# Attention half of an output projection moved from between the steps of a state scan into the pair loop ahead of it

### What is the reference?

```python
h = x
xn = rms_norm(h, norm1_w)
z = xn @ w_in
att = dsa_sparse_attention(q, k, v, iq, ik, iw)        # (512, 512)
rw = rwkv7_time_mix(r, kr, vr, wd, ad, gd, ...)        # (512, 512), 8 heads of 64
h = h + concatenate([att, rw], axis=-1) @ w_out        # (512, 1024) @ (1024, 1024)
h = h + moe_ffn(rms_norm(h, norm2_w), ...)

def step(S, inp):                                      # the state of each RWKV head
    sa = einsum("bhij,bhj->bhi", S, kk_t)
    S = S * w_t - sa * (kk_t * a_t) + v_t * k_t
    return S, einsum("bhij,bhj->bhi", S, r_t)
```

### Which lines change?

Two groups of the attention half now stand in each pair of the loop: one behind the products of level 2, one behind those of level 8 (`LEVELS[1]` and `LEVELS[3]`). They take banks of the ring, and VectorE adds each to the residual in its place in the loop. The groups behind the scan steps and their additions are gone, and the counts of the semaphore `h_ok` are lower by eight.

```diff
-def out_group(nc, m, g, ks):
+def out_group(nc, m, g, ks, to):
     t, half = g // 2, g % 2
     for k in ks:
-        mm = nc.tensor.matmul(out_bank(m, g)[:, :], m.xT[:, k, t * P:(t + 1) * P],
+        mm = nc.tensor.matmul(to[:, :], m.xT[:, k, t * P:(t + 1) * P],
                               m.wo[:, k, half * 512:(half + 1) * 512], start=(k == ks[0]), stop=(k == ks[-1]))
...
             made += [(("T", p, b, z), "dve") for z in range(2)]
+            made += [(("OA", 2 * p + i), "dve") for i in range(2) if LEVELS[2 * i + 1] == b]
...
                         end(mm)
+                    for i in range(2):
+                        if LEVELS[2 * i + 1] == b:
+                            if p + i == 0:
+                                pe.wait_ge(wo_in, 64)
+                            o = begin(("OA", 2 * p + i))
+                            end(out_group(nc, m, 2 * p + i, range(NP), o))
...
-            def out_attention(g):
-                if g == 0:
-                    pe.wait_ge(wo_in, 64)
-                if g >= 2:
-                    pe.wait_ge(h_ok, g - 1)
-                out_group(nc, m, g, range(NP)).then_inc(out_up, 1)
...
-                out_attention(c - 1)
             head_sums(NT - 1)
             spread_root(NT - 2)
-            out_attention(2 * NT - 1)
             head_squares(NT - 1)
...
                         if p < NP - 1 and 0 <= first + 2 + hh < 8:
                             vector_step(p + 1, first + 2 + hh)
+                    for i in range(2):
+                        if LEVELS[2 * i + 1] == b:
+                            key = ("OA", 2 * p + i)
+                            dve.wait_ge(up, n_up[key])
+                            hh = m.h3[:, p, i * 512:(i + 1) * 512]
+                            take(key, V.tensor_tensor(hh, hh, bk(key)[:, :], ALU.add))
...
-                if c >= 2:
-                    add_out(c - 2)
             invert(NT - 2)
             centre(NT - 1)
-            add_out(2 * NT - 2)
             finish(NT - 2)
             gated(NT - 1)
-            add_out(2 * NT - 1)
             invert(NT - 1)
```

More of the change, by code:

```diff
@@ L1148, in spread_root @@
                 mm.then_inc(spread_up, 1)
-            def out_attention(g):
-                if g == 0:
-                    pe.wait_ge(wo_in, 64)
-                if g >= 2:
-                    pe.wait_ge(h_ok, g - 1)
-                out_group(nc, m, g, range(NP)).then_inc(out_up, 1)
             def out_rwkv(t, half):
                 pe.wait_ge(mixed, t + 1)
-                pe.wait_ge(h_ok, 2 * NT + 2 * t + half - 1)
-                out_group(nc, m, 2 * t + half, range(NP, KD)).then_inc(out_up, 1)
+                if t >= 1:
+                    pe.wait_ge(h_ok, 2 * t + half - 1)
+                out_group(nc, m, 2 * t + half, range(NP, KD), out_bank(m, half)).then_inc(out_up, 1)
             def turn_h(t):
-                pe.wait_ge(h_ok, 2 * NT + 2 * (t + 1))
+                pe.wait_ge(h_ok, 2 * (t + 1))
                 if t >= 1:
@@ L1302, in norm_rows @@
             def norm_rows(t):
-                act.wait_ge(h_ok, 2 * NT + 2 * (t + 1))
+                act.wait_ge(h_ok, 2 * (t + 1))
                 C(m.xh3[:, t, :], m.h3[:, t, :], ACT.Square, accum_out=m.ss[:, t:t + 1]).then_inc(ss_ok, 1)
@@ L1477, in finish, with add_out @@
                 V.tensor_tensor(mix(t), mix(t), zr[:, 8:8 + NP, t * P:(t + 1) * P], ALU.add).then_inc(mixed, 1)
[L1479 to L1483, removed]
+            def add_out(g):
+                dve.wait_ge(out_up, g + 1)
                 hh = m.h3[:, g // 2, (g % 2) * 512:(g % 2 + 1) * 512]
@@ L1530, in _ @@
                     variance(t - 1)
-                add_out(2 * NT + 2 * t)
+                add_out(2 * t)
                 if t == 0:
@@ L1535, in _ @@
                     choose(t - 1)
-                add_out(2 * NT + 2 * t + 1)
+                add_out(2 * t + 1)
             variance(NT - 1)
```

### What did one profiled run look like?

How to read it: one execution, slowest core, us unless ns; L and a number is a source line. 1 busy time by engine, 2 the same in 40 slices (tenths; PEclk the granted TensorE clock), 3 DMA queues, 4 the chain that set the end, 5 groups by cost and what they waited for, 6 DMA issues and landing times. The chain is left out here.

```text
span 1674.7 us, 26843 instructions
## 1 busy us (share of the span) xinstructions
PE 1508.1 (90%) x10225; PEld 1004.8 (60%) x10225; DVE 999.1 (60%) x1330; ACT 667.9 (40%) x717; POOL 276.5 (17%) x242
## 2 busy tenths in 40 slices
PE   5999988799999639999999999999999999999991
PEld 4887765488865436646645645646646645656650
DVE  3379966755334386656656656656646746745744
ACT  3333434322211343544544544534534634634520
POOL 3001211311100100202202202202202202202110
PEclk8998989778799659999999999999999999999995
DMA  4221201100000258999999999999999999999986
GB/s 132 79 73 51 63 1 41 71 4 3 3 14 13 71 227 344 419 420 421 421 411 422 404 417 419 402 415 419 409 403 418 414 414 416 402 421 417 402 334 256
DMA packets 86196, 455.80 MB, mean 272 GB/s; under 512 B 13414, under 2 KB 27807, under 8 KB 36883
## 3 DMA queue, kind: packets, MB, share of 16 engines
q1 hardware_dynamic: 77808, 437.99, 64.6%
q0 software_dynamic: 7392, 16.79, 2.6%
q10 hardware_dynamic: 930, 0.10, 0.0%
HBM read 447.23 MB, written 16.78 MB: 277 GB/s over the span
## 5 line engine op out<-in xcount | busy, mean ns | idle before, releaser
L2133 DVE TENSOR_TENSOR weights_lo<-weights_raw,weights_hi 128x2048 fp32r<-128x2048 f32 x192 | 430.3, 2287 | 145.7 <-ACT weights_hi L2060 143.9
L2060 ACT ACTIVATE weights_hi<-weights_raw 128x2048 fp32r<-128x2048 f32 x192 | 357.7, 1905 | 43.3 <-DMA weights_raw<-in_exp_w_down 30.4
L1960 PE MATMUL bank<-weights_hi,gathered_parts 128*128 128x512 f32 x1024 | 256.8, 393 | 3.0 <-DVE gathered_parts L2140 3.0
L1980 PE MATMUL bank<-weights_raw,gathered_small 128*64 128x512 f32 x1024 | 230.3, 597 | 0.0
L1960 PEld LDWEIGHTS bank<-weights_hi,gathered_parts 128*128 128x128 f32 x1024 | 192.0, 189 | 52.2 <-issue 9.4
L1902 POOL TENSOR_TENSOR small<-small 128x1 f32<-128x1 f32 x48 | 59.0, 1229 | 822.8 <-DVE out_rows L2229 584.3
L1960 PE MATMUL bank<-weights_hi,activation_parts 128*128 128x512 f32 x512 | 138.5, 414 | 20.8 <-ACT weights_hi L2060 20.5
L1980 PEld LDWEIGHTS bank<-weights_raw,gathered_small 128*64 128x64 f32 x1024 | 69.2, 137 | 129.4 <-issue 125.6
L1960 PE MATMUL bank<-weights_lo,gathered_parts 128*128 128x512 f32 x512 | 137.4, 390 | 0.0
L1960 PEld LDWEIGHTS bank<-weights_hi,activation_parts 128*128 128x128 f32 x512 | 94.6, 194 | 54.2 <-ACT weights_hi L2060 28.9
L1980 PE MATMUL bank<-weights_raw,activation_small 128*64 128x512 f32 x512 | 120.4, 602 | 0.0
(11 more groups left out here) (417 smaller groups left out, 2253.8 us busy)
## 6 DMA issues: line engine op xcount, KB each, us to landing
weights_raw<-in_exp_w_gu SPq DMA_DIRECT2D x256, 1024.0 KB, 12.5
weights_raw<-in_exp_w_down SPq DMA_DIRECT2D x128, 1024.0 KB, 12.8
ring<-in_w_in SPq DMA_DIRECT2D x13, 1024.0 KB, 5.1
weights_raw<-y_rows SPq DMA_DIRECT2D x16, 512.0 KB, 10.2
w<-in_w_out SPq DMA_DIRECT2D x4, 1024.0 KB, 8.5
h<-in_x SPq DMA_DIRECT2D x4, 512.0 KB, 4.9
xn_rows<-xh SPq DMA_DIRECT2D x4, 512.0 KB, 2.6
out<-h SPq DMA_DIRECT2D x4, 512.0 KB, 5.8
```

Source lines behind the costliest of these rows:

```text
L1960: mm = MM(o[:, :], stationary, w[:, q, c0 + j * 512:c0 + (j + 1) * 512], start=first, stop=False)
L1980: mm = MM(o[SB * i:SB * (i + 1), :], stationary, w[:, 512 * i:512 * (i + 1)], start=first, stop=False)
L2060: C(w_hi[:, s % 4, :], raw8[:, j, :], ACT.Copy).then_inc(hi_ok, 1)
L2133: V.tensor_tensor(w_lo[:, s % 4, :], raw8[:, j, :], w_hi[:, s % 4, :].bitcast(F32), ALU.subtract).then_inc(lo_ok, 1)
```

### How fast was the old version?

| what | value |
|---|---|
| median of three runs | 1671.19 us (1667.14 to 1673.6) |
| profiled execution, its own time | 1676.49 us |
| span of the profile | 1674.7 us |
| TensorE busy in the span | 1508.1 us (90%) |
| VectorE busy in the span | 999.1 us (60%) |
| second pair (360.70 to 397.81 us) | 37.11 us, granted clock 0.86 |
| third pair's first 37.09 us (397.81 to 434.90 us) | granted clock 0.68 |
| scan with the attention half (473.10 to 521.00 us) | 47.90 us, granted clock 1.00 |

### What was expected?

TensorE was taken to bound both the scan and the pair loop. Pairs adding 29 us and the scan giving back 20 us made +9 us, less 3 us for the third pair +6 us: 1677 us, range 1661 to 1692 us.

### Did it help?

| kernel | median | lowest to highest |
|---|---|---|
| before | 1671.61 us (20 runs) | 1665.82 to 1675.64 us |
| after | 1658.63 us (20 runs) | 1656.58 to 1672.75 us |

The profiled execution of after has a span of 1655.0 us against 1674.7 us. That difference of 19.7 us is larger than the one of the medians, mostly because the profiled execution of before (1676.49 us) lies 5 us above its own median; so stretches are read from the traces, and what the change is worth from the medians. The twenty runs of after fall into two bunches: fifteen from 1656.58 to 1661.16 us and five from 1669.47 to 1672.75 us, the latter no faster than before. The mean falls by 9.9 us (1671.4 to 1661.5 us), less than the median.

What follows compares the result with a forecast made beforehand.

Steps and rivals of the forecast that it cites:

- the pair loop was to grow by 29 us less 3 us: Pair loop: 6 + 3.5 - 0.7 - 1.5 = 7.3 us a pair, 29 us for four; shorter third-pair low stretch saves 3 us.
- The group behind the first level was to land at clock 0.50 and take 6 us: Pair loop, first level: granted clock falls from 0.94 to 0.50, so the group takes up to twice as long, about 6 us.
- The small products were to gain 1.5 us a pair from the clock, and 3 us more in the third pair: Pair loop: groups use up part of the low-clock stretch, sparing small products 1.5 us a pair; third pair about 3 us.
- 0.7 us a pair was to be hidden behind VectorE's steps: Pair loop: VectorE's step after the third level hides perhaps 0.7 us of the added group work in each pair.
- The scan was to give back 20 of its 28 us: Scan: eight groups fill about 28 us; without them the remaining chain takes 28 us, so about 20 us come back.
- The bare chain of TensorE, VectorE and ScalarE steps: Scan without the groups: a chain of short steps on the three engines, estimated at 28 us.
- The other side: Dense groups pull the clock up, pairs grow 4 us each, scan gives 24 us: about 1658 us; over 0.5% faster, chance 0.2.

### Why was the prediction wrong?

The forecast was 1677 us, within 1661 to 1692 us: the pair loop was to grow by 29 us less 3 us, and the scan to give back 20 us. The kernel takes 1658.63 us against 1671.61 us.

**Main cause.** The eight groups cost about the same TensorE time in either place, 27 us between the scan steps and 28 us at full clock in the pair loop. But in the pair loop TensorE's granted clock, which before had been at 0.50 (1.2 GHz) for part of each pair, stayed at 1.00 (2.4 GHz) with them, and the small products around them ran faster; so the pair loop grew by only 15 us. With the groups of the scan kept and the same eight added, unused, to the pairs, the kernel took 1685.64 us: 15.1 us more than before (1670.51 us in the same comparison) and 27.0 us more than the kernel after. So 15 - 27 = -12 us, of the 13.0 us measured. That the clock makes the difference is shown; that it is the density of the groups that keeps the clock up, and not the time at which they make the idle stretches come, is argued.

**The group behind the first level was to land at clock 0.50 and take 6 us: this step failed.** It was read from a fall of the clock from 0.94 to 0.50 behind a stretch in which TensorE was busy 2.06 of 4 us. In the second pair of the kernel after that stretch is still there (2.05 of 4 us), but the clock stays at 1.00 and the group takes 3.70 us. The reading itself was sound for one group alone: with only a group behind level 2 in each pair the clock fell to 0.50 in all four and the group of the second took 5.80 us. What was missed is that the clock need not fall with both groups in each pair: the mean clock of the four pairs was 0.82 before and 1.00 after. The Trainium skill, "TensorE: Matmul & The Clock Gate", Part 1: The HAM clock gate, states that "the default state is throttled, and activity releases the throttle". The traces agree in part: with the one group behind level 2 the clock was back within the 4 us in which the group ended (mean 0.77), but in the third pair of before TensorE's records say busy 4.00 of 4 us and the clock stays at 0.50.

**The small products were to gain 1.5 us a pair from the clock, and 3 us more in the third pair: mis-sized.** TensorE is busy 136.7 us in the four pairs before and 145.1 us after, 8.4 us more, although eight groups were added that had taken 27.3 us in the scan. So the other products shrank by 19 us of busy time. In elapsed time: a group behind level 2 costs 3.63 us at full clock, and one behind level 8 costs 3.2 us where VectorE makes the next pair's vectors and 3.9 us in the last pair. Four and three and one of them are 14.5 + 9.7 + 3.9 = 28.1 us, and the pairs grew by 10.9 us in the traces. The clock gave back 17 us there, and 28.1 - 15.1 = 13 us by the medians, since the profiled execution of before lay 5 us above its median. Its third pair alone spent 24 us at half speed (2 x (1 - 0.71) x 41.75 us). In all the pair loop was to grow by 4 x 7.3 - 3 = 26 us and grew by 15.

**0.7 us a pair was to be hidden behind VectorE's steps: about right.** By the cost of the group behind level 8 it is 0.4 us in each of three pairs; with the groups moved behind levels 16 and 32, the one pair that stayed at clock 1.00 took 0.67 us more. This is 1 to 2 us in all; the rival cause, that the groups fill idle time of TensorE, explains no more: outside its busy time TensorE has 12.0 us in the pairs before and 14.5 us after.

**The scan was to give back 20 of its 28 us: mis-sized.** It gave back all, 52.28 - 25.01 = 27.27 us from the start of the scan to the first addition of the RWKV half. The bare chain of TensorE, VectorE and ScalarE steps was put at 28 us for a stretch of 47.90 us, a guess of latencies; by what the scan gave back it is 47.90 - 27.27 = 20.6 us. In the 25.01 us that are left TensorE is busy 22.73 us at clock 1.00 and VectorE 17.50 us. The groups had stood in TensorE's order, not in gaps of the chain, and without them TensorE still bounds the scan. This part alone gains nothing, though: with the attention half made behind the scan instead the kernel took 1672.28 us.

**The other side was named.** The prediction's strongest case against itself, with the clock pulled up, pairs growing by 4 us and more back from the scan, gave 1658 us. Pairs one, two and four grew by 4.09, 3.85 and 3.74 us, the third shrank by 0.78 us, and the scan gave 27 us.

**What stays open.** What makes the clock fall in one pair and not in another was not settled. Behind the same half-idle stretch it fell in all four pairs before, in all four with the attention half behind the scan and in all four with one group behind level 2; in three of four with the groups behind levels 16 and 32, and in two of four with one group behind level 8; in none with both groups, be it in the kernel after or with the groups of the scan kept. In the first pair the groups cannot be the reason: up to that stretch all these kernels do the same work, and the clock fell in three of them and held in four, two of which have no group until level 8 or 16. Nor is a short idle stretch all of it. In the first pair of before the clock fell only after TensorE had been busy again for some 2 us:

```profile
330.00:332.00 2.00, 0.37 (x13) 0.38 (x14) 1.77 (x5) 0.00 (x0) 1.92 (x2) 1.00 0.00 0
332.00:334.00 2.00, 2.00 (x75) 1.97 (x73) 0.74 (x3) 0.38 (x1) 1.69 (x2) 0.96 0.03 8
334.00:336.00 2.00, 2.00 (x46) 1.87 (x46) 1.61 (x4) 0.38 (x1) 0.00 (x0) 0.50 0.00 0
```

A rival that no run tested is the timing: the groups also change the length of the pairs (36.77, 37.11 and 41.75 us before, 40.86 to 40.97 us after), and so when each idle stretch comes. Pairs made longer by the same time without dense products would tell. Of the twenty runs of the kernel after, fifteen took 1656.6 to 1661.2 us at mean clock 0.942 to 0.945, and five 1669.5 to 1672.8 us at 0.934 to 0.940; low stretches that come back in the pairs would account for the 12 us between them, but no trace shows such a run. The Trainium skill says in the same part of that page that warm-up varies from run to run, as the hardware's watch over activity runs freely and does not begin with the kernel; these two bunches fit that and do not show it.

### What carries over to other kernels?

Price moved TensorE work at both clocks that the stretch may have with it, not only at the clock that it has without it: here dense 128x512 products set among many small ones paid for 13 of their 28 us as the clock stayed at full speed. A stretch that is fully busy at clock 0.50 behind a short idle one is worth trying as a place for dense work, rather than one that is already at 1.00. But run it many times and at more than one place: the same eight groups behind levels 16 and 32 gained next to nothing (1668.98 us against 1670.51 us), and five of twenty runs of the better place gained nothing either. In the scan, where TensorE was busy 51.11 of 52.28 us, taking work out gave all its time back, and the change was worth what the new place took less.

### What did the runs show of the hardware?

- The same level of small float32 products took 2.56 us at clock 1.00 and 4.08 us at 0.50, 1.6 times as long. A group of dense ones took 3.70 us at full clock and 5.80 us when it began at 0.50.
- TensorE's records said busy 4.00 of 4 us in stretches that stayed at clock 0.50, of small products alone; in the third pair of before one lasted over 20 us. Two windows of it are below. The Trainium skill, "TensorE: Matmul & The Clock Gate", HAM oscillation, describes a clock that falls again in every tile of a loop behind a wait; the four pairs of before agree, each with a low stretch (mean clocks 0.86, 0.86, 0.71, 0.85), and the four pairs of after, at 1.00 with the same half-idle stretch, show that the fall is not certain.
- One unused group in each pair cost 11 us (behind level 2) or 14 us (behind level 8), and both together 15 us: here the costs of TensorE work did not add up. Against their cost at full clock (14.5, 13.6 and 28.1 us) the first is 3 us lower, the second about equal and the third 13 us lower.

```profile
418.00:422.00 4.00, 4.00 (x102) 3.93 (x100) 1.16 (x5) 0.68 (x3) 0.00 (x0) 0.50 0.02 4
422.00:426.00 4.00, 4.00 (x96) 3.87 (x96) 1.16 (x4) 0.68 (x3) 0.00 (x0) 0.50 0.02 4
```
